# Four more buffers for raw weight chunks in the MLP of a fused transformer layer

### What is the reference?

```python
def reference(x, mem, ...):
    x = mixer_sublayer(x, ...)                    # attention branches, gates, w_out
    x = cross_sublayer(x, mem, g_cross, g_mem, w_cq, w_ckv, w_co)
    x = mlp_sublayer(x, g_mlp, w_1, w_2)
    return rmsnorm(x, g_final)

def cross_sublayer(x, mem, ...):                  # 4 heads, 256 memory tokens
    q = rmsnorm(x, g_cross) @ w_cq
    k, v = jnp.split(rmsnorm(mem, g_mem) @ w_ckv, 2, axis=-1)
    ...
    return x + o @ w_co

def mlp_sublayer(x, g_mlp, w_1, w_2):             # w_1: 1024 x 4096, w_2: 4096 x 1024
    h = rmsnorm(x, g_mlp)
    a = jax.nn.relu(jnp.einsum('bsd,df->bsf', h, w_1))
    return x + jnp.einsum('bsf,fd->bsd', a * a, w_2)
```

### What was edited?

Four raw buffers, 10 to 13, are added for chunks from 57 (`RAW_MLP`) on. Number 10 lies over `mem_hi`, 11 over `mem_lo`, 12 and 13 over `kx` and `vx`. Chunks 57 to 60 take them first; from 61 on ten buffers are used in turn, the four new ones, 0 to 2 and 3 to 5. The first use of 10 and 11 waits until TensorE has finished chunk `VX[3]`, the last that reads the memory rows; the first use of 12 and 13 waits until the last product of the cross attention (`xpv`). No other engine's instructions are altered.

```diff
--- before.py
+++ after.py
@@ -78,8 +78,8 @@
 W_RING = 3
 RAW_FIRST = 3
 RAW_QUERY, RAW_GATES, RAW_LESS = 5, 10, 19
-RAW_MORE = 35
-RAW_SLOTS = 10
+RAW_MORE, RAW_MLP = 35, 57
+RAW_SLOTS = 14
 
 
 def w1_chunk(i, part):
@@ -93,12 +93,13 @@
 
 def raw_slots():
 
-    extra = {0: [], RAW_QUERY: [8, 9], RAW_GATES: [6, 7], RAW_LESS: [], RAW_MORE: [3, 4, 5]}
+    extra = {0: [], RAW_QUERY: [8, 9], RAW_GATES: [6, 7], RAW_LESS: [], RAW_MORE: [3, 4, 5], RAW_MLP: [10, 11, 12, 13]}
+    kept = {RAW_MLP: [3, 4, 5]}
     slot, turn, before, last, uses = [], [], [], {}, {}
     for c in range(N_CHUNK):
         if c in extra:
 
-            order, begun = extra[c] + sorted(range(RAW_FIRST), key=lambda s: last.get(s, s)), c
+            order, begun = extra[c] + sorted([*range(RAW_FIRST), *kept.get(c, [])], key=lambda s: last.get(s, s)), c
         s = order[(c - begun) % len(order)]
         slot.append(s)
         before.append(last.get(s))
@@ -197,20 +198,21 @@
         raw = raw + raw_extra
         _, hT_hi, hT_lo = hidden_t
         own_hi, own_lo = sb("own_hi", KD, P, dt=F32R), sb("own_lo", KD, P, dt=F32R)
-        (past_hi, past_lo), (mem_hi,) = overlay(
+        (past_hi, past_lo), (mem_hi,), raw_past = overlay(
             "region_past", 2 * KD * P, [("past_hi", F32R, KD, P), ("past_lo", F32R, KD, P)],
-            [("mem_hi", F32R, KD, MEM)])
-        (x_sq,), (rope_a, rope_b, rot0, rot1), (mem_lo,) = overlay(
+            [("mem_hi", F32R, KD, MEM)], [("raw10", F32, CW)])
+        (x_sq,), (rope_a, rope_b, rot0, rot1), (mem_lo,), raw_rope = overlay(
             "region_rope", 2 * D, [("x_sq", F32, NEAR_TOKENS + P)],
             [("rope_a", F32, NCOL), ("rope_b", F32, NCOL), ("rot0", F32, NCOL), ("rot1", F32, NCOL)],
-            [("mem_lo", F32R, KD, MEM)])
+            [("mem_lo", F32R, KD, MEM)], [("raw11", F32, CW)])
         rot = [rot0, rot1]
         (zeros,), (mem_tile,), (ks_rot,), (x_res,) = overlay(
             "region_x", D, [("zeros", F32, P + WARM_COLS)], [("mem_tile", F32, D)], [("ks_rot", F32, NEAR, P)],
             [("x_res", F32, D)])
-        (k1T, v1), (kx, vx), x_feat_near = overlay(
+        (k1T, v1), (kx, vx), x_feat_near, raw_near = overlay(
             "region_near", 2 * NEAR * NCOL, [("k1T", F32, 4, NEAR_TOKENS), ("v1", F32, NEAR, NCOL)],
-            [("kx", F32, KD, MEM), ("vx", F32, 2, D)], [(f"x_feat{k}", F32, NEAR_TOKENS) for k in range(4, KD)])
+            [("kx", F32, KD, MEM), ("vx", F32, 2, D)], [(f"x_feat{k}", F32, NEAR_TOKENS) for k in range(4, KD)],
+            [("raw12", F32, CW), ("raw13", F32, CW)])
         (ksT, vs), (qxT,) = overlay(
             "region_swa", 2 * NEAR_TOKENS, [("ksT", F32, NEAR_TOKENS), ("vs", F32, NEAR, P)], [("qxT", F32, KD, P)])
         (sp, pT), (xp, xpT), (hid,), x_feat, (ang, turns_), (_, raw9) = overlay(
@@ -219,7 +221,7 @@
             [("hid", F32, 2, NCOL)], [(f"x_feat{i}", F32, NEAR_TOKENS) for i in range(4)],
             [("ang", F32, TILES, 32), ("turns_", F32, TILES, 32)], [("pad_s", F32, NCOL), ("raw9", F32, CW)])
         x_feat = x_feat + x_feat_near
-        raw = raw + raw_query + [raw9]
+        raw = raw + raw_query + [raw9] + raw_past + raw_rope + raw_near
 
         bank = [ctx.enter_context(nc.psum_tensor(f"bank{b}", [P, NCOL], F32)) for b in range(8)]
         o_bank = bank[3]
@@ -295,6 +297,12 @@
                 if before is not None:
 
                     sy.wait_ge(w_lo_v, 2 * (before + 1))
+                elif c >= RAW_MLP + 2:
+
+                    sy.wait_ge(xpv, 2)
+                elif c >= RAW_MLP:
+
+                    sy.wait_ge(w_used, VX[XH - 1] + 1)
                 elif c >= RAW_MORE:
 
                     sy.wait_ge(dpv, PAIRS)
```

### Where does the old version spend its time?

How to read it: one execution, slowest core, us unless ns; L and a number is a source line. 1 busy time by engine, 2 the same in 40 slices (tenths; PEclk the granted TensorE clock), 3 DMA queues, 4 the chain that set the end, 5 groups by cost and what they waited for, 6 DMA issues and landing times.

```text
span 407.2 us, 5856 instructions; the slowest of 8 cores (405.0 to 407.2 us)
## 1 busy us (share of the span) xinstructions
PE 397.0 (97%) x2293; PEld 332.3 (82%) x2293; DVE 312.6 (77%) x445; ACT 271.6 (67%) x366; POOL 3.2 (1%) x7
## 2 busy tenths in 40 slices
PE   7999999999999999999999999999999999999993
PEld 3888888988877777777799898989988888888773
DVE  1798867469987847799863889874379988897886
ACT  3783714267656494977792857886569988876872
POOL 0020000000000000000000000000000000000000
PEclk9999999999999999999999999999999999999998
DMA  7999340069995825766579999988548999999931
GB/s 190 336 303 331 117 139 0 2 185 301 296 274 202 293 103 205 208 208 207 208 238 319 343 335 311 310 312 262 170 154 303 307 330 331 344 336 334 344 147 52
DMA packets 17051, 98.64 MB, mean 242 GB/s; under 512 B 2304, under 2 KB 3584, under 8 KB 6144
## 3 DMA queue, kind: packets, MB, share of 16 engines
q1 hardware_dynamic: 16592, 97.55, 73.2%
q10 hardware_dynamic: 432, 0.73, 0.5%
HBM read 97.74 MB, written 0.52 MB: 241 GB/s over the span
## 4 chain that ended last, share of the span: by engine, by line
PE 75%; DVE 10%; DMA 9%; ACT 3%; issue 1%; SPq 0%; DVEq 0%; ACTq 0%
PE bank L1193 12%; PE bank L1200 12%; PE bank L1195 10%; DMA raw<-in_weights 9%; DVE w_lo L741 6%; PE bank L1161 5%; PE bank L1176 5%; PE bank L1177 5%; PE bank L1180 5%; PE bank L1487 2%; PE bank L1489 2%; PE bank L1488 2%; PE bank L1206 2%; PE bank L1239 2%; PE bank L1242 2%; PE bank L1245 2%
## 5 line engine op out<-in xcount | busy, mean ns | idle before, releaser
L741 DVE TENSOR_TENSOR w_lo<-raw,w_hi 128x1024 fp32r<-128x1024 f32 x168 | 197.2, 1221 | 42.4 <-ACT w_hi L381 41.0
L381 ACT ACTIVATE w_hi<-raw 128x1024 fp32r<-128x1024 f32 x168 | 167.9, 1053 | 36.6 <-DMA raw<-in_weights 12.2
L1193 PE MATMUL bank<-w_hi,own_hi 128*128 128x512 f32 x208 | 79.7, 401 | 0.0
L1195 PE MATMUL bank<-w_hi,own_lo 128*128 128x512 f32 x176 | 68.8, 391 | 0.0
L1200 PE MATMUL bank<-w_lo,own_hi 128*128 128x512 f32 x208 | 55.8, 390 | 0.0
L1200 PEld LDWEIGHTS bank<-w_lo,own_hi 128*128 128x128 f32 x208 | 39.0, 188 | 8.3
L1193 PEld LDWEIGHTS bank<-w_hi,own_hi 128*128 128x128 f32 x208 | 38.9, 188 | 8.5 <-issue 1.2
L1195 PEld LDWEIGHTS bank<-w_hi,own_lo 128*128 128x128 f32 x176 | 33.1, 188 | 6.3
L1176 PE MATMUL bank<-w_hi,mem_hi 128*128 128x256 f32 x64 | 18.5, 289 | 0.0
L1487 PE MATMUL bank<-mem_hi,w_hi 128*128 128x256 f32 x64 | 18.4, 287 | 0.0
L869 DVE TENSOR_TENSOR rope_a<-bank,cos_t 128x512 f32<-128x512 f32 (+1 forms) x18 | 10.4, 577 | 10.3 <-PE bank L1180 7.0
(11 more groups left out here) (210 smaller groups left out, 684.2 us busy)
## 6 DMA issues: line engine op xcount, KB each, us to landing
raw<-in_weights SPq DMA_DIRECT2D x84, 1024.0 KB, 9.8
x_feat<-in_x_turned SPq DMA_DIRECT2D x8, 320.0 KB, 10.7
gates<-in_gate_bias SPq DMA_DIRECT2D x1, 1024.0 KB, 9.9
raw<-in_weights SPq DMA_DIRECT2D x1, 768.0 KB, 9.0
past_raw<-in_x_turned SPq DMA_DIRECT2D x1, 512.0 KB, 14.2
gain<-in_g_mem SPq DMA_DIRECT2D x1, 512.0 KB, 11.3
gain<-in_g_cross SPq DMA_DIRECT2D x1, 512.0 KB, 13.8
mem_tile<-in_mem SPq DMA_DIRECT2D x1, 512.0 KB, 15.4
```

Of the source, the lines that this page charges most:

```text
L381: act.activation(w_hi_t[c % W_RING][:, cols], raw[RAW_SLOT[c]][:, cols], ACT.Copy).then_inc(w_hi, 1)
L741: dve.tensor_tensor(w_lo_t[c % W_RING][:, cols], raw[RAW_SLOT[c]][:, cols], w_hi_t[c % W_RING][:, cols].bitcast(F32), ALU.subtract).then_i ...
L1193: pe.matmul(dst, hi[:, 4 * part + k, :], whi, start=part == 0 and k == 0, stop=False)
L1195: pe.matmul(dst, lo[:, 4 * part + k, :], whi, start=False, stop=False)
```

### What were the times without the change?

| | |
|---|---|
| time, median of 3 runs | 408.02 us (407.83 to 408.65) |
| the profiled execution's own time | 408.98 us |
| its span on the slowest core, core 5 | 407.2 us |
| spans of cores 0 to 7 | 406.1, 405.6, 406.7, 405.0, 405.0, 407.2, 406.1, 405.0 us |
| granted TensorE clock, mean of each core | 0.994 to 0.997 of full speed |
| busy on core 5: PE, DVE, ACT | 397.0, 312.6, 271.6 us |
| HBM read per core | 97.74 MB |

### What happened to the run time?

The kernel needs nearly the same time, 0.15% less.

The ratio of the time after to the time before, over executions that alternated on one chip, is 0.9985, with a 95% interval of 0.9978 to 0.9992: 0.15% faster, by 0.5 to 0.6 us. The medians over all 22 executions of each are 407.49 us and 408.00 us. Left out of every ratio, range and median of executions from here on are those in which some cores ran at a lower clock (2 of the 22 after the change and 4 of the 22 before it); the others lie between 407.25 and 407.93 us after the change (median 407.4), and between 407.34 and 409.28 us before it (median 407.9). 406.3 us were forecast.

What follows compares the result with a forecast made beforehand. The prediction took the MLP to be bounded by weight transfers and, close by, TensorE's pace; removing core 5's 1.7 us loss to late weights gave 408.02 - 1.7 = 406.3 us, range 405.2 to 407.9 us.

Steps and rivals of the forecast that it cites:

- The direction and the mechanism: Late MLP: transfers need 3.1 us a chunk, TensorE 2.8; more stock ends the waits; faster by over 0.2%, chance 0.77.
- the term of 1.7 us: MLP, first activation to first final add: core 5 loses 2.2 - 0.5 = 1.7 us to late weights, against core 3.
- a late start of another core: End of kernel: no change if another core's late start, not its late weights, set the end; within 0.2%, chance 0.18.
- The lead: Idle transfers between 276 and 306 us, 2.9 + 4.2 + 5.5 = 12.6 us: transfers should lead by up to 12 us more.
- The feared cost: Between 276 and 306 us: earlier transfers on eight cores delay the MLP's start, giving about 409.5 us; slower, chance 0.05.
- Two limits that lie close: In the MLP: transfers at 342 GB/s take about 3.1 us a chunk; TensorE, fully busy, an estimated 2.8 us.

### Why the prediction missed the size of the gain

**The measured outcome and its main cause.** The kernel became 0.15% faster (0.9985, interval 0.9978 to 0.9992), from 408.0 to 407.5 us, because weights no longer arrive late at the end of the MLP. The waits of ScalarE for weights went from 8.9 us on the slowest core to none, and the stretch from the first MLP activation to the first final add, 78.9 to 81.2 us on the eight cores before, became 78.9 us on all of them. To the start of the last add it was 82.9 to 84.7 us before and 82.9 us after. That this is the cause was shown by a kernel that had the old six buffers but brought only half the bytes of each MLP chunk from 57 on: with late weights taken away in that other way, and no transfer brought forward, it had the same 78.9 us on every core and a ratio of 0.9989 (0.9978 to 1.0000), the same gain within the noise. With one buffer fewer than before, the time rose by 0.69% (0.50% to 0.87%).

**The direction and the mechanism were right.** The prediction said that transfers run slower than TensorE in the MLP, about 3.1 us against 2.8 us a chunk, that the stock of raw buffers hides this until late, and that more stock removes the waits. Its 2.8 us was an estimate; on core 5 after the change TensorE passed 25 chunks between the first and the last MLP activation, from 316.4 to 387.8 us, about 2.86 us a chunk. After the change the chain of work that ended last is 89% TensorE with no transfer listed in it, where transfers had 9%.

**The step that failed is the term of 1.7 us.** The prediction took the loss of core 5 to late weights as 1.7 us more than that of core 3, read in the profiled execution, and subtracted it from the median time, 408.02 us; the medians came out 0.5 us apart. The profiled execution is not the median one: it took 408.98 us. The term fits its own execution, 408.98 - 1.7 = 407.3 us, and the profile after is of an execution of 407.25 us. In the median execution there is less to remove. A second profile of the kernel before, of an execution of 407.85 us, had a slowest core, core 0, that was only 1.0 us over the 78.9 us, and of this only 0.5 us reached the last add. The slowest span had a median of 406.1 us over nine executions of the kernel before and of 405.6 us over the twenty after the change. The table of the first profile had the warning in it: the profiled execution's own time stood almost 1 us above the median and above the highest of the three times, and the span of its slowest core stood 0.5 us above the next.

**The term was near right for its own execution partly by luck.** It compared first final adds, and these do not show what reaches the end: VectorE starts them behind its own last `w_lo` split. On core 5 the first add was 2.3 us late, the last add 1.8 us, and TensorE's last products 1.3 us (counted from the first MLP activation, against 78.9, 82.9 and 82.1 us without late weights). On core 3 these were 0.7, 0.2 and 0.0 us. The two errors, a first add that looks too late and a core 3 that was late itself, nearly cancel: 1.7 us by the prediction, 1.8 us by the last add. In both profiles of the kernel before, the loss reached the end through VectorE's late splits; on the slowest core of the second, TensorE's last products were not late at all.

**What remains is set by another core.** Once the late weights are gone, the slowest core is the one that enters the MLP last: first activations at 315.8 to 316.6 us over the cores, plus 88.8 to 89.1 us from there to the end of the span. Both numbers stood in the profile before: core 0 entered last, at 316.6 us, and core 4, with no loss (78.9 us to the first add), took 88.8 us to the end. Their sum, 405.4 us, is the slowest span of the profile after. The prediction had named a late start of another core as what would leave no change; it left a smaller one.

**The lead was sized wrong too, with no effect on the time.** The prediction counted 12.6 us of idle transfers between 276 and 306 us as fillable. The first new transfer went out only at 294.37 us, when the memory rows had been used up, and the share between 286 and 296 us stayed at 0.58. The last transfer ended about 7.0 us earlier on core 5, not 12 us, and a part of that came from a higher rate and not from filled gaps. A kernel with only two of the four places ended its transfers 6.7 us earlier, had no wait for weights either, and the same 78.9 us, and a ratio of 0.9989 (0.9977 to 1.0001): the third and the fourth place show no use of their own.

**The feared cost did not appear.** Earlier transfers on eight cores at once did not delay the MLP: its first activation came at 315.4 to 316.6 us before and at 315.8 to 316.6 us after.

**Two limits that lie close.** The change moved the transfers in time, and it also made them some 2.5% faster at the same full share: from 316 to 376 us the eight cores got 333 GB/s on average before and 341.5 GB/s after; with two of the four places it was 341 GB/s. What raised the rate was not tested. The Trainium skill (HBM Reference, Specifications (TRN2)) gives about 358 GB/s as a core's share when both cores of a pair stream. The traces before and after, with all eight cores at full share, have 325 to 350 GB/s in their stretches of 10 us from 326 to 376 us, a little under that figure, which agrees with it.

**Busy matmuls hid part of the loss.** TensorE's last products came 1.3 us late on core 5 before. There the matmul row showed 0.44 and 0.30 us idle in the last two stretches, while the busy time of its weight loads was 7.59 and 7.66 us against 8.30 and 8.26 us without late weights, 1.3 us less in all, which is the whole of the delay. The Trainium skill (Perfetto Trace Analysis, Identifying the Most-Contended Engine) says that matmul busy time is a poor measure on TensorE and to take the busy share of LDWEIGHTS instead; the trace of core 5 agrees.

What stays open is why the loss varies between executions. The kernel before had medians of 407.9 us in two sets of executions and of 408.3 and 408.5 us in two later ones, all of the same code. The change was compared directly only beside the first, so whether its gain is larger where the kernel before takes 408.5 us was not measured.

### What carries over to other kernels?

A loss that only some cores have, and not always the same amount, has to be sized against the execution it was seen in: compare the profile's own time with the median before a difference from the profile is taken off the median. To find what more buffers are worth, look for a core without the loss or take the waits away in another manner, and give the rest of the path its own number; the gain ends at the next limit, here TensorE's pace after the latest start. Measure the loss at the last event that the end depends on: an earlier one, here the first final add, can be late for a reason that is partly made up again. Count as fillable only the idle transfer time after the new buffer's region is free, and stop adding buffers when that is full.

### What did the runs show of the hardware that I had not expected?

Eight cores with the same program and the same amount of data get their weights at different times: in one execution of the kernel before, the waits of ScalarE for weights from 300 us on ranged from 1.2 us (core 1) to 8.9 us (core 5), and in another from 1.0 us (core 3) to 6.1 us (core 6). The stretch from the first MLP activation to the first final add was up to 2.3 us longer in the first of these, while without late weights it was the same on all eight cores to 0.1 us. So this variation between cores came with the transfers. Both times the core with the longest waits had the longest stretch, but waits of 3.3 us on core 4 in the first cost nothing: its stretch was 78.9 us.

More raw buffers came with a higher rate at the same full share of the transfers. From 316 to 376 us the eight cores averaged 333 and 334 GB/s in the two profiles with six buffers, and 341 and 341.5 GB/s with eight and ten.
